# Two more weight slots ahead of the mixer, and four modulation tiles moved between stages

### What does this kernel compute?

```python
def first_block(x, ...):                       # twice
    h = rms_norm(x, g_pre)
    proj = h @ w_in                            # 24 units of token rows, 24 units of columns per layer
    o_a, o_b, o_c = attention_a(...), latent_attention_b(...), neighbourhood_attention_c(...)
    y = concatenate([o_a, o_b, o_c]) @ w_out   # "last projection", 16 units
    return x + rms_norm(y, g_post)

def second_block(x, c, ...):
    mod = silu(c) @ w_ada + b_ada              # six vectors of 2048: 96 modulation tiles of 1 MB
    h = modulated(rmsnorm(x, g_mix), mod)
    x = x + gate * (mixer(h) @ w_out)          # mixer: sparse attention and retention
    h = modulated(rmsnorm(x, g_ffn), mod)
    x = x + gate * peer_ffn(h)                 # query projection, top-k routing, gathered expert rows
    return rmsnorm(x, g_final)
```

### What does the change do?

- Two dead areas become slots for one mixer unit each. The one at `ACTS + 12288` is filled from step 10 of the second layer's column stage, once the heads are turned (`qk_ready`); the one at `ACTS + 4096` from step 0 of its last projection, once attention is done. Together with two slots that were used before, four mixer units are now loaded early instead of two.
- The second layer's last projection works on 8 modulation tiles instead of 12, all before step 10, and the second row stage on 23 instead of 19. Four of these tiles have places of their own in the area of the column results (`more_slot`), dead between the layers, and are loaded at the end of the first layer.
- What lay in these areas moves: scratch output of the sums of squares goes to PSUM, the decay table becomes an input of its own that is loaded later, and the constants of the second block and the gains `gpost` are asked for earlier.

```diff
-MIX_EARLY = (9, 12)
+MIX_EARLY = (0, 7, 10)
+MIX_FIRST_AT = 10
-ADA_TM, ADA_FM, ADA_ATT, ADA_WO = (15, 19), 13, 6, 12
-ADA_LAYER = [tm + ADA_FM + ADA_ATT + ADA_WO for tm in ADA_TM]
+ADA_TM, ADA_FM, ADA_ATT, ADA_WO = (15, 23), 13, 6, (12, 8)
+ADA_LAYER = [tm + ADA_FM + ADA_ATT + wo for tm, wo in zip(ADA_TM, ADA_WO)]
+ADA_MORE = 4
...
-def last_tiles_after(j):
-
-    return share(ADA_WO, WO_G * R - 2, j) if j < WO_G * R - 2 else 0
+ADA_ENDS = (WO_G * R - 2, WO_G * R - 6)
+
+
+def last_tiles_after(l, j):
+
+    return share(ADA_WO[l], ADA_ENDS[l], j) if j < ADA_ENDS[l] else 0
...
-        lsquares = area(ROT, T, 512)
+        lsquares = ps[:, 4:6, :]
...
+        more_slot = [area(ACTS + 6144 + i * DM, DM) for i in range(ADA_MORE)]
+
         slots = [ring[:, i, :] for i in range(R)] + ada_slot + [crow] + [area(WH + i * UNIT, UNIT) for i in range(R)] + [
             area(ACTS + 6144, UNIT), area(ACTS + 8192, UNIT), area(HH + KD * SEQ, UNIT), area(HH + KD * SEQ + UNIT, UNIT),
-            area(ACTS + 1024, UNIT), area(ACTS + 4096, UNIT), area(HH, UNIT), area(HH + UNIT, UNIT)]
+            area(ACTS + 1024, UNIT), area(ACTS + 4096, UNIT), area(HH, UNIT), area(HH + UNIT, UNIT),
+            area(ACTS + 12288, UNIT), area(ACTS + 4096, UNIT)]
...
-        xscratch, gscratch = area(ACTS + 4096, T, 512), area(ACTS + 5120, 512)
+        xscratch, gscratch = ps[:, 6:8, :], ps[:, 1, :]
...
-        OPENS = [0] * R + [-R] * R + [-1, 0, -1, 0] + [-2 * R] * 2 + [0] * 2 + [47, 49] + [50] * 2
+        OPENS = [0] * R + [-R] * R + [-1, 0, -1, 0] + [-2 * R] * 2 + [0] * 2 + [47, 49] + [50] * 2 + [-4 * R, -3 * R]
...
+        MORE_FROM = ADA_LAYER[0] + ADA_SLOTS
+
+        def in_turn(k):
+            return k if k < MORE_FROM else k - ADA_MORE
+
+        def is_more(k):
+            return MORE_FROM <= k < MORE_FROM + ADA_MORE
...
+        def left_by(k):
+            return 0 if k < ADA_SLOTS or is_more(k) else k - ADA_SLOTS + 1 if not MORE_FROM <= k - ADA_MORE < MORE_FROM + ADA_SLOTS else k - ADA_SLOTS - ADA_MORE + 1
...
+                    elif slot_of(u) == 5 * R:
+                        sp.wait_ge(qk_ready, 2 * LAYERS)
+                    elif slot_of(u) == 5 * R + 1:
+                        sp.wait_ge(o_done, ROUNDS * LAYERS)
...
                 for j in range(FM_G * R):
+                    if l == LAYERS - 1 and j == MIX_FIRST_AT:
+                        load(U_MIX + R)
                     if j + 1 + R < (FM_G + LAT_G) * R:
                         load(base + TM_G * R + j + 1 + R)
...
                     if l == LAYERS - 1 and j in MIX_EARLY:
-                        load(U_MIX + R + MIX_EARLY.index(j))
-                    tiles(ahead, last_tiles_after(j))
-                    ahead += last_tiles_after(j)
-            for u in range(U_MIX + R + len(MIX_EARLY), UNITS):
+                        load(U_MIX + R + 1 + MIX_EARLY.index(j))
+                    taken += last_tiles_after(l, j)
+                    ahead = tiles_left(ahead, taken)
+                    if l < LAYERS - 1 and j == WO_G * R - 2:
+                        sp.wait_ge(hl_done, 4 * (l + 1))
+                        sp.wait_ge(yg_done, 5 * (l + 1))
+                        sp.wait_ge(gg_done, 8 * (l + 1))
+                        tiles(ahead, ADA_MORE)
+                        ahead += ADA_MORE
+            for u in range(U_MIX + R + 1 + len(MIX_EARLY), UNITS):
                 load(u)
...
-                pool.wait_ge(o_done, ROUNDS * (l + 1))
+                if l == LAYERS - 1:
+                    pool.wait_ge(bias_masked, l + 1)
+                    pool.sem_inc(passed, 1)
+                    pool.dma_start(area(C2, CONST2_W), const2).then_inc(const_ready, 16)
+                pool.wait_ge(s_full, ROUNDS * (l + 1))
                 pool.sem_inc(passed, 1)
                 pool.dma_start(gpost, g_post[l]).then_inc(gpost_ready, 16)
-                if l == LAYERS - 1:
-                    pool.dma_start(area(C2, CONST2_W), const2).then_inc(const_ready, 16)
...
+            pool.dma_start(decayed, decay).then_inc(const_ready, 16)
```

### What does the profiler show before the change?

The page is one execution under the profiler, slowest core; times in us unless marked ns, Lnnn a source line. Parts: engine busy times, 40 slices in busy tenths (PEclk is TensorE's granted clock), DMA queues, the critical chain, the costliest instruction groups (busy, mean ns, idle before and its releaser), DMA issues.

```text
span 1325.5 us, 16148 instructions; the slowest of 8 cores (1316.4 to 1325.5 us)
## 1 busy us (share of the span) xinstructions
PE 1221.2 (92%) x6631; PEld 911.5 (69%) x6631; DVE 845.3 (64%) x1002; ACT 473.6 (36%) x722; POOL 194.2 (15%) x174
## 2 busy tenths in 40 slices
PE   8999999999999999999999999999999997776675
PEld 6788988887888888888888788756667743221121
DVE  4576889979988876779988988721113314633333
ACT  5534544435455444364443554321113221110010
POOL 0100143510002000014440000100000012332330
PEclk9999999999999999999999999999999997555555
DMA  9999977998499599996799679999999998999996
GB/s 276 339 339 325 332 255 238 336 318 288 148 337 342 185 323 345 327 344 221 259 346 330 205 237 342 341 342 341 340 337 341 333 340 296 332 341 335 340 344 234
DMA packets 61080, 406.84 MB, mean 307 GB/s; under 512 B 6448, under 2 KB 10672, under 8 KB 13136
## 3 DMA queue, kind: packets, MB, share of 16 engines
q1 hardware_dynamic: 50528, 330.82, 74.0%
q0 software_dynamic: 10480, 75.00, 16.7%
HBM read 405.27 MB, written 0.26 MB: 306 GB/s over the span
## 4 chain that ended last, share of the span: by engine, by line
PE 54%; DMA 24%; DVE 16%; ACT 3%; issue 2%; POOL 2%; SPq 0%; POOLq 0%; ACTq 0%; DVEq 0%
PE ps L670 23%; DMA BIG<-in_u_rows,BIG 11%; DMA ring<-in_stream 6%; PE ps L705 5%; DVE wl L2006 4%; PE ps L958 4%; PE ps L924 3%; PE ps L709 3%; DMA aring<-in_ada 2%; PE ps L934 2%; DMA BIG<-in_ada 2%; DMA BIG<-in_stream 2%; DVE aring L2024 1%; ACT wh L1382 1%; DVE BIG L2670 1%
## 5 line engine op out<-in xcount | busy, mean ns | idle before, releaser
L2006 DVE TENSOR_TENSOR wl<-ring,wh 128x2048 fp32r<-128x2048 f32 (+1 forms) x128 | 292.7, 2286 | 107.1 <-ACT wh L1382 106.0
L1382 ACT ACTIVATE wh<-ring 128x2048 fp32r<-128x2048 f32 (+2 forms) x129 | 240.4, 1863 | 214.8 <-PE ps L670 107.6
L670 PE MATMUL ps<-wh,hhl 128*128 128x512 f32 (+1 forms) x1280 | 295.9, 383 | 2.9 <-ACT wh L1382 1.8
L670 PEld LDWEIGHTS ps<-wh,hhl 128*128 128x128 f32 x1280 | 234.2, 188 | 48.7 <-issue 3.4
L705 PE MATMUL ps<-hhl,wh 128*128 128x512 f32 x768 | 183.4, 391 | 1.9 <-ACT wh L1382 1.9
L1382 ACT ACTIVATE BIG<-ps 128x256 f32<-128x256 f32 (+3 forms) x134 | 73.2, 547 | 258.7 <-PE ps L958 50.9
L705 PEld LDWEIGHTS ps<-hhl,wh 128*128 128x128 f32 x768 | 141.1, 188 | 29.8 <-issue 2.3
L670 PE MATMUL ps<-wl,hhl 128*128 128x512 f32 (+1 forms) x640 | 153.6, 382 | 1.8 <-DVE wl L2006 1.8
L2024 DVE SCALAR_TENSOR_TENSOR aring<-aring,BIG 128x2048 f32<-128x2048 f32 x64 | 146.3, 2289 | 12.5 <-DMA aring<-in_ada 12.5
L1382 ACT ACTIVATE BIG<-BIG 128x256 f32<-128x256 f32 (+6 forms) x138 | 59.6, 433 | 254.9 <-DVE BIG L2670 160.1
L1871 POOL TENSOR_TENSOR BIG<-BIG 128x256 f32<-128x256 f32 x48 | 89.4, 1865 | 404.2 <-DVE BIG L2016 404.2
(11 more groups left out here) (293 smaller groups left out, 1182.7 us busy)
## 6 DMA issues: line engine op xcount, KB each, us to landing
ring<-in_stream SPq DMA_DIRECT2D x145, 1024.0 KB, 13.4
aring<-in_ada SPq DMA_DIRECT2D x64, 1024.0 KB, 11.7
BIG<-in_stream SPq DMA_DIRECT2D x50, 1024.0 KB, 23.8
BIG<-in_ada SPq DMA_DIRECT2D x32, 1024.0 KB, 12.0
aring<-in_stream SPq DMA_DIRECT2D x12, 1024.0 KB, 17.8
ring<-in_stream SPq DMA_DIRECT2D x8, 640.0 KB, 12.2
ring<-in_stream SPq DMA_DIRECT2D x8, 512.0 KB, 13.5
X<-in_x SPq DMA_DIRECT2D x4, 512.0 KB, 12.7
```

Of the source, the lines that this page charges most:

```text
L670: last = mm(ps[:, 2 * pair + t, 0:cols], lhs[:, k, tok], rhs[:, s % 2, w], start=s == 0 and kk == 0 and j == 0, stop=s == R - 1 and kk == ...
L1382: return nc.scalar.activation(o, i, func, **kw)
L2006: return tt(blocks(wl[:, c % 2, :], cols), blocks(ring[:, c, :], cols), blocks(wh[:, c % 2, :].bitcast(F32), cols), ALU.subtract)
```

### How fast was the old version?

| | before |
|---|---|
| median of 3 runs | 1329.62 us |
| profiled execution | 1327.34 us, span of the slowest core 1325.5 us |
| cores | 1316.4 to 1325.5 us |
| busy: TensorE, VectorE, ScalarE, GpSimd | 92%, 64%, 36%, 15% |
| DMA | 406.84 MB, mean 307 GB/s |
| chain that ended last | PE 54%, DMA 24%, DVE 16% |

### What was predicted before the run?

Where the change acts, the DMA engines were taken to bound the time. Gains of 14 and 1.5 us less a 2 us loss gave about 13.5 us back: 1316 us, range 1306 to 1328.

### What happened to the run time?

Slower: a run takes 1.1% more time than it did.

The changed kernel takes 1.0108 times as long as before (95% interval 1.0078 to 1.0138).

What follows compares the result with a forecast made beforehand.

Steps and rivals of the forecast that it cites:

- the transfers get ahead by about 20 us: Ahead of 780 us, tiles, mixer units and earlier constants use idle DMA time, putting transfers about 20 us ahead.
- this lead gives back about 14 us of a 19.9 us wait for the last weights: Before the last query projection units, the chain's 19.90 us DMA wait was to shrink by about 14 us.
- the four tiles fill the hole at 440 us: Idle DMA time at 440 us (share 0.28) was to take the four modulation tiles, worth 12.4 us of transfers.
- the first mixer unit fills the hole at 610 us: Idle DMA time at 610 us (share 0.52) was to take one 1,024 KB mixer unit, worth 3.1 us.
- The 2 us taken off for the second row stage and the held queue: Loss of 2 us for 9.2 us more VectorE work in the second row stage and the weight queue held at step 10.
- The 13.65 us row of the chain: At the second row stage's end, the chain was said to wait already 13.65 us for weights.
- the last projection gets 1 to 2 us shorter: With four VectorE tiles of 2.29 us less, the last projection may end 1 to 2 us earlier.
- The strongest way to the other side: VectorE late in the second row stage and the held queue stall TensorE over 15 us, little returns: about 1332 us.

### Why was the prediction wrong?

It said 1316 us with a range of 1306 to 1328, some 13.5 us less than before; the kernel takes 1.1% more. Two things went wrong. Nothing comes back at the end: TensorE had waited for weights there for only 5.2 us (mean of 8 cores), where 14 us were credited, and the change makes the last weights come later after the mixer's start, not earlier. And 11.8 us are lost between the start of the second row stage and the last projection (131.3 to 134.8, 136.2 to 139.6 and 55.9 to 60.8 us), because of the four modulation tiles and of the first mixer unit. With the four tiles put back, the row and column stages took 130.5 and 135.9 us; with that unit asked for in the last projection, attention took 56.0 us; with both, all three stages were as before, while the moved scratch output and the earlier constants stayed.

- That the transfers get ahead by about 20 us was right in size. Before, they had a share of 1.00 from the mixer's start to 1095 us. In the changed kernel (core 0) they idle for some 20 us in that stretch, an estimate from the shares of its windows (0.78 from 1000 to 1050, 0.96 from 1050 to 1095, 0.55 from 1095 to 1111). Where they are full they run at 341 to 347 GB/s. The Trainium skill, "DMA: Bandwidth & Descriptors", section "Specifications", gives about 358 GB/s as one core's share of the HBM; this trace stays a few per cent below that.

- That this lead gives back about 14 us of a 19.9 us wait for the last weights: this step failed. The 19.90 us row of the chain runs from the request of the last unit to its landing. TensorE was idle for weights in it, and in the whole stretch from the mixer's start, for 5.9 us on that core (1.38, 2.03, 0.45 and 2.08) and for 4.1 to 6.2 on all. Its clock fell after these waits, which made them dearer, but VectorE, busy with the first half of the routing until then, waited only 9.10 us for the last scores (core 1). More than that couldn't come back, however early the bytes were there. Even that didn't: the kernel took 457.5 us from the mixer's start to the end, against 456.0, and TensorE's waits for weights grew to 7.4 us (mean of 6 cores). The reason is in which slot each unit gets. Before, the last six units of the query projection went to slots whose last unit was used 10 steps earlier. The two new slots shifted the order, and now the last eight go to slots used only 8 steps earlier. So eight units are asked for in one go, from 1105.92 to 1113.29 us, after the transfers had idled (share 0.32 from 1100 to 1110 us), where six were before (1089.91 to 1095.34), behind transfers that were still full. The last request comes 229.0 us after the mixer's start instead of 227.1. With the same slots dealt out another way the hole closed, TensorE waited 4.1 us and the stretch took 455.3 us.

- That the four tiles fill the hole at 440 us and cost little but 9.2 us of VectorE work failed. The load fell into the hole (share 0.28 to 0.99), but the tiles were then worked on one after the other, and for four steps none of the three slots of the other tiles came free. The transfers idled at 480 to 500 us (share 0.77, 1.01 before), and what they didn't bring was missing from 548 us on: ScalarE's waits for weights grew from 23.9 to 34.7 us. The same tiles in turn with the others, with the same bytes and the same VectorE work, brought the row stage from 134.0 to 129.6 us. The column stage didn't follow: 139.3 us with the tiles in turn, 135.9 with the four tiles back in the last projection. Whether the tiles' bytes or VectorE's work cost these 3.4 us was not settled.

- That the first mixer unit fills the hole at 610 us failed too. It can be asked for only when the heads are turned (VectorE's last turn ends at 647.17 on core 0, and the request comes at 647.20), just as the hole ends; the transfers are full from 650 on. Its 3.1 us pushed back what VectorE needed at the stage's end, and TensorE waited 4.30 us at 719 us. Holding the queue at that point without loading the unit cost nothing (55.8 us from the column stage's end to the last projection, 56.0 with neither).

- The 2 us taken off for the second row stage and the held queue were the mis-sized term: 11.8 us. The held queue has no part in it, and VectorE's extra work none in the row stage. The 13.65 us row of the chain that was read as a wait at that stage's end is again a time from request to landing.

- That the last projection gets 1 to 2 us shorter was right: 94.0 against 95.3 us.

- The strongest way to the other side, TensorE stalled by over 15 us and little back at the end, was near what happened in size (11.8 us and none back) but not in cause: it named VectorE and the held queue. Its time of 1332 us doesn't follow from it; 15 us more than before and little back would be over 1340 us.

### What carries over to other kernels?

A transfer on the chain isn't a wait: its row can start at the request. Before crediting earlier bytes, add up the idle times of TensorE that a transfer ended (here 5.9 us beside a row of 19.90), and look how long the next engine on the path was idle (9.10 us here): it can't start earlier than its own work lets it.

A hole in the transfers is only worth something if the bytes can be asked for in it and if no slot that feeds the following stretch is kept from refilling; look at which slot comes free when, not only at the share. New slots can also change which slot every later unit gets: work out the whole placement before and after, to the last unit. And extra tiles with places of their own should be worked on in turn with those of the ring, not ahead of them.

### What did the runs show of the hardware that was not expected?

On a chip that granted 0.81 through most of the program, before took 1438.0 us (median), and two variants of the change that keep the four tiles in the row stage took 1.0044 (tiles in turn) and 1.0022 times that (tiles one after the other, the first mixer unit asked for later, the queue held). Elsewhere the changed kernel took 1.0108 times as long as before, and with only that unit asked for later 1.0076. With TensorE slower, the transfers have more time per step; that this is why the loss is smaller fits the window below, but the changed kernel itself wasn't run there. The Trainium skill, "TensorE: Matmul & The Clock Gate", section "Seeing it yourself", describes a clock of 13/16 (0.81) for a die on which three or more cores run dense matmuls; 0.81 is the number that the rows show, but most cores of the other executions kept 1.00 through the same work with all eight running. From 530 to 550 us, core 0, the transfers of the variant with the tiles one after the other had a share of 0.40, and TensorE was busy throughout:

```profile
530.00:550.00 20.00, 20.00 (x78) 16.62 (x77) 14.60 (x10) 6.90 (x5) 0.00 (x0) 0.81 0.40 147
```
